# Few-row matmuls and DMA repetition for the bias rows and the cumulative-sum rows

## The diff under test

The bias rows of all 8 heads are made by one matmul with 8 output rows, behind tile 2, and copied once to SBUF. The store to DRAM then reads each head's row 128 times from its one partition, in place of 128 partitions that each hold it. The cumulative sums of all 16 heads are made by one pair of matmuls with 16 output rows, behind tile 5, copied to SBUF by VectorE, stored to DRAM as one row by ScalarE's queue behind tile 6, and read back by GpSimd's queue into all 128 partitions in four loads of four heads, into the two buffers quad (512 KB each). VectorE's segments read SBUF in place of PSUM, and wait for a load at every fourth head.

```diff
-        toep = [sb(f"toep{j}", [P, 512], at=part) for j in range(2)]
+        bias_row = sb("bias_row", [P, 512], at=part)
+        acs_row = sb("acs_row", [P, 512], at=part)
...
-            def toeplitz(h):
+            def bias_rows():
+                pe.wait_ge(relb_loaded, 16)
+                pe.wait_ge(pool_set, 2)
+                nc.tensor.matmul(bank[3][0:HEADS1, :], relb[0:33, :], cst[0:33, C_BUCKET:C_BUCKET + 512],
+                                 start=True, stop=True).then_inc(toep_done, 1)
+
+            def scores(h):
+
                 if h == 0:
-                    pe.wait_ge(relb_loaded, 16)
-                    pe.wait_ge(pool_set, 2)
-                if h >= 2:
-                    pe.wait_ge(toep_copied, h - 1)
-                nc.tensor.matmul(bank[3 + h % 2][:], relb[0:33, h:h + 1].to_broadcast([33, P]),
-                                 cst[0:33, C_BUCKET:C_BUCKET + 512], start=True, stop=True).then_inc(toep_done, 1)
-
-            def scores(h):
-
-                if h == 0:
-                    pe.wait_ge(toep_copied, HEADS1)
+                    pe.wait_ge(toep_copied, 1)
...
-                nc.tensor.matmul(bank[5][:, 48:64], causal[:, 0:P], dta[:, 16:32], start=False,
-                                 stop=True).then_inc(acs_done, 1)
+                nc.tensor.matmul(bank[5][:, 48:64], causal[:, 0:P], dta[:, 16:32], start=False, stop=True)
+                rows = bank[5][0:SSM_H, T:2 * T]
+                nc.tensor.matmul(rows, dta[:, 0:16], causal, start=True, stop=False)
+                nc.tensor.matmul(rows[:, P:T], dta[:, 16:32], causal[:, 0:P], start=False, stop=True
+                                 ).then_inc(acs_done, 1)
...
-            def acs_rows(h):
-
-                if h == 0:
-                    pe.wait_ge(dt_step, 13)
-                else:
-                    pe.wait_ge(seg_done, h)
-                at = T * (h % 2)
-                nc.tensor.matmul(bank[5][:, at:at + T], dta[:, h:h + 1].to_broadcast([P, P]), causal,
-                                 start=True, stop=False)
-                nc.tensor.matmul(bank[5][:, at + P:at + T], dta[:, 16 + h:17 + h].to_broadcast([P, P]),
-                                 causal[:, 0:P], start=False, stop=True).then_inc(acsb_done, 1)
...
-                if 2 <= n < 2 + HEADS1:
-                    toeplitz(n - 2)
+                if n == 2:
+                    bias_rows()
...
-                if 0 <= n - SSM_AT < SSM_H:
-                    acs_rows(n - SSM_AT)
...
-            def toep_copy(h):
-                act.wait_ge(toep_done, h + 1)
-                if h >= 2:
-                    act.wait_ge(toep_out[h % 2], 16 * (h // 2))
-                nc.scalar.activation(toep[h % 2][:], bank[3 + h % 2][:], ACT.Copy).then_inc(toep_copied, 1)
+            def bias_rows_copy():
+                act.wait_ge(toep_done, 1)
+                nc.scalar.activation(bias_row[0:HEADS1, :], bank[3][0:HEADS1, :], ACT.Copy).then_inc(toep_copied, 1)
...
-                if 2 <= n < 2 + HEADS1:
-                    toep_copy(n - 2)
+                if n == 2:
+                    bias_rows_copy()
...
+                if n == 6:
+                    act.wait_ge(acs_rows, 1)
+                    act.dma_start(acs_d.rearrange("a (h t) -> (a h) t", t=T), acs_row[0:SSM_H, 0:T]
+                                  ).then_inc(acs_stored, 16)
...
+            pool.wait_ge(toep_copied, 1)
             for h in range(HEADS1):
 
-                pool.wait_ge(toep_copied, h + 1)
-                pool.dma_start(toep_d[h:h + 1, 0:P * 512].rearrange("a (p n) -> (a p) n", n=512), toep[h % 2][:]
+                pool.dma_start(toep_d[h:h + 1, 0:P * 512].rearrange("a (p n) -> a p n", n=512),
+                               bias_row[h:h + 1, :].unsqueeze(1).to_broadcast([1, P, 512])
                                ).then_inc(toep_out[h % 2], 16)
             for j in range(2):
                 pool.wait_ge(toep_out[j], 16 * (HEADS1 // 2))
             for h in range(HEADS1):
                 skew = toep_d[h:h + 1, P:P + P * 511].rearrange("a (p n) -> (a p) n", n=511)
                 pool.dma_start(bias[:, h, :], skew[:, 0:T]).then_inc(bias_in, 16)
+            pool.wait_ge(acs_stored, 32)
+            for q in range(4):
+                if q >= 2:
+                    pool.wait_ge(seg_done, 4 * q - 4)
+                pool.dma_start(quad[q % 2][:].rearrange("p h t -> p (h t)"),
+                               acs_d[0:1, 4 * T * q:4 * T * (q + 1)].to_broadcast([P, 4 * T])
+                               ).then_inc(acs_loaded[q % 2], 16)
...
             def segments(h):
-                dve.wait_ge(acsb_done, h + 1)
+                if h % 4 == 0:
+                    dve.wait_ge(acs_loaded[h // 4 % 2], 16 * (HEADS1 // 2 + 1 + h // 8))
                 if h >= 2:
                     dve.wait_ge(mt_done, h - 1)
-                b = bank[5][:, T * (h % 2):T * (h % 2) + T]
+                b = quad[h // 4 % 2][:, h % 4, :]
                 nc.vector.tensor_scalar(seg[h % 2][:, 0:T], b, acs[:, h:h + 1], 0.0, ALU.subtract, ALU.min)
                 nc.vector.tensor_scalar(seg[h % 2][:, T:T + P], b[:, P:T], acs[:, 16 + h:17 + h], 0.0,
                                         ALU.subtract, ALU.min).then_inc(seg_done, 1)
...
                 if n == 5:
                     dve.wait_ge(acs_done, 1)
                     dt_op(nc.vector.tensor_copy(acs, bank[5][:, 32:64]))
+                    nc.vector.tensor_copy(acs_row[0:SSM_H, 0:T], bank[5][0:SSM_H, T:2 * T]).then_inc(acs_rows, 1)
```

More of the change, by code:

```diff
@@ L399, in build @@
         bank = [ctx.enter_context(nc.psum_tensor(f"bank{j}", [P, 512], F32)) for j in range(8)]
+        acs_d = nc.dram_tensor("acs", (1, SSM_H * T), F32, kind="Internal").ap()
         toep_d = nc.dram_tensor("toeplitz", (HEADS1, P * 512 + 512), F32, kind="Internal").ap()
@@ L427, in build @@
         cb_done, cb_masked = sem("cb_done"), sem("cb_masked")
-        acsb_done, seg_done, decay_done, mt_done, y_done, y_read, y_gated = (
-            sem("acsb_done"), sem("seg_done"), sem("decay_done"), sem("mt_done"), sem("y_done"),
+        acs_rows, seg_done, decay_done, mt_done, y_done, y_read, y_gated = (
+            sem("acs_rows"), sem("seg_done"), sem("decay_done"), sem("mt_done"), sem("y_done"),
             sem("y_read"), sem("y_gated"))
@@ L471, in build @@
         HEAD_KK, GN_SQ, GN_SUM = 5, 14, 6
+        acs_stored, acs_loaded = s_x[0], toep_out
         weighed, h_raw_done = mix_hi, dt_act
```

## The program it belongs to

```python
def moba_attention(q, k, v, rel_bias):          # 256 tokens are one block, so n_sel == 0
...
        lg_own = (jnp.einsum('bhqd,bhtd->bhqt', qc, k_own) * scale).astype(jnp.float32) \
            + bias_h[:, t5_bucket(rel_own)].astype(jnp.float32)
        lg_own = jnp.where(rel_own >= 0, lg_own, NEG)
        if n_sel == 0:
            p_own = jax.nn.softmax(lg_own, axis=-1).astype(v.dtype)
            return jnp.einsum('bhqt,bhtd->bhqd', p_own, v_own)

def ssd_chunked(x, dt, a, bm, cm):              # L = 128
...
    a_cs = jnp.cumsum((dt * a).reshape(bsz, nc, L, g, hg), axis=2)
...
    seg = a_cs[:, :, :, None] - a_cs[:, :, None, :]
    decay = jnp.exp(jnp.where(causal, seg, -jnp.inf))
    cb = jnp.einsum('bclgn,bcsgn->bclsg', cc, bc)
    y_diag = jnp.einsum('bclsg,bclsgh,bcsghp->bclghp', cb, decay, xc)

def first_block(...):
        h = rms_norm(x, ln_mix_pre[l])
        proj = h @ w_in[l]
        q, k, v, z, xbc, dt_raw = jnp.split(proj, splits, axis=-1)
        attn = moba_attention(q.reshape(shp), k.reshape(shp), v.reshape(shp), rel_bias)
        ssm = mamba2_mixer(z, xbc, dt_raw, ...)
        mixed = jnp.concatenate([attn, ssm], axis=-1) @ w_out[l]
```

## The kernel as it stood

| | |
|---|---|
| time, median of 3 | 3450.74 us (3445.03 to 3453.64) |
| the profiled execution: time | 3449.55 us |
| the profiled execution: span | 3447.8 us |
| mean granted TensorE clock | 0.995 |
| TensorE busy | 3327.2 us (97%) |
| VectorE busy | 2564.5 us (74%) |
| ScalarE busy | 1609.3 us (47%) |
| GpSimd busy | 131.9 us (4%) |
| DMA, mean over the span | 191 GB/s |

### Its profile

The page is one execution under the profiler, slowest core; times in us unless marked ns, Lnnn a source line. Parts: engine busy times, 40 slices in busy tenths (PEclk is TensorE's granted clock), DMA queues, the critical chain, the costliest instruction groups (busy, mean ns, idle before and its releaser), DMA issues.

```text
span 3447.8 us, 68503 instructions
## 1 busy us (share of the span) xinstructions
PE 3327.2 (97%) x24846; PEld 2959.5 (86%) x24846; DVE 2564.5 (74%) x4463; ACT 1609.3 (47%) x2555; POOL 131.9 (4%) x143
## 2 busy tenths in 40 slices
PE   8999999999999999988888999999999999999998
PEld 6888878888888777777777899899999999999998
DVE  6766587776868788776665688877777887777776
ACT  5445554444444555543334522454544545454543
POOL 0000000000000000000000001100001010101000
PEclk9999999999999999999999999999999999999999
DMA  5534545555555544430002545688878788878764
GB/s 194 176 136 163 188 144 177 192 171 191 183 191 184 192 132 141 140 111 9 9 15 86 179 158 175 242 278 282 280 268 286 282 319 265 299 255 304 251 230 158
DMA packets 176239, 658.33 MB, mean 191 GB/s; under 512 B 20080, under 2 KB 28400, under 8 KB 167408
## 3 DMA queue, kind: packets, MB, share of 16 engines
q1 hardware_dynamic: 159744, 559.15, 48.1%
q0 software_dynamic: 16336, 97.03, 7.7%
HBM read 637.99 MB, written 17.04 MB: 190 GB/s over the span
## 4 chain that ended last, share of the span: by engine, by line
PE 82%; DVE 9%; DMA 3%; ACT 3%; issue 2%; ACTq 0%; DVEq 0%; SPq 0%
PE bank L609 47%; PE bank L611 23%; PE bank L1002 5%; DMA raw<-in_v_tab 3%; DVE w_lo L2113 2%; PE bank L1305 2%; DVE hot_row L3088 1%; ACT w_hi L1390 1%; DVE hot_col L3083 1%; DVE proj L2730 1%; PE bank L973 0%; DVE h_tok L3114 0%; PE bank L947 0%; PE bank L1013 0%; DMA gates<-g_stage 0%
## 5 line engine op out<-in xcount | busy, mean ns | idle before, releaser
L609 PE MATMUL bank<-h_two,w_hi 128*128 128x512 f32 (+1 forms) x5360 | 1821.9, 390 | 26.9 <-DVE w_lo L2113 19.2
L611 PE MATMUL bank<-h_two,w_lo 128*128 128x256 f32 (+1 forms) x5360 | 1466.8, 274 | 0.0
L2113 DVE TENSOR_TENSOR w_lo<-raw,w_hi 128x1024 fp32r<-128x1024 f32 (+1 forms) x1054 | 1228.5, 1184 | 232.8 <-ACT w_hi L1390 230.9
L1390 ACT ACTIVATE w_hi<-raw 128x1024 fp32r<-128x1024 f32 (+1 forms) x1054 | 1044.6, 1024 | 459.7 <-PE bank L611 239.9
L609 PEld LDWEIGHTS bank<-h_two,w_hi 128*128 128x128 f32 x5360 | 1006.7, 188 | 217.3 <-issue 19.6
L611 PEld LDWEIGHTS bank<-h_two,w_lo 128*128 128x128 f32 x5360 | 1016.6, 190 | 1.2 <-issue 1.0
L609 PE MATMUL bank<-p_two,w_hi 128*128 128x448 f32 x1792 | 569.9, 376 | 3.1 <-DVE acc L2154 2.4
L611 PE MATMUL bank<-p_two,w_lo 128*128 128x224 f32 x1792 | 475.9, 266 | 0.0
L609 PEld LDWEIGHTS bank<-p_two,w_hi 128*128 128x128 f32 x1792 | 336.2, 188 | 37.4 <-DVE w_lo L2113 6.3
L611 PEld LDWEIGHTS bank<-p_two,w_lo 128*128 128x128 f32 x1792 | 342.2, 191 | 0.0
L1399 ACT ACTIVATE stage<-bank 128x256 f32<-128x256 f32 (+1 forms) x242 | 89.2, 369 | 412.1 <-PE bank L611 412.0
(11 more groups left out here) (417 smaller groups left out, 3261.5 us busy)
## 6 DMA issues: line engine op xcount, KB each, us to landing
raw<-in_u_tab SPq DMA_DIRECT2D x256, 512.0 KB, 5.3
raw<-in_v_tab SPq DMA_DIRECT2D x256, 512.0 KB, 5.4
raw<-in_w_up SPq DMA_DIRECT2D x176, 512.0 KB, 4.2
raw<-in_w_in SPq DMA_DIRECT2D x174, 512.0 KB, 3.7
raw<-in_w_out SPq DMA_DIRECT2D x64, 512.0 KB, 4.1
raw<-in_w_down SPq DMA_DIRECT2D x64, 512.0 KB, 3.5
raw<-in_w_pq SPq DMA_DIRECT2D x32, 512.0 KB, 4.6
gates<-g_stage POOLq DMA_DIRECT2D x14, 896.0 KB, 6.4
```

Of the source, the lines that this page charges most:

```text
L609: first = nc.tensor.matmul(o[:, 0:2 * width].rearrange("p (a t) -> p a t", a=2), wh, pair[:, :, 0:width], start=(k == 0), stop=False)
L611: last = nc.tensor.matmul(o[:, width:2 * width], wl, pair[:, 0, 0:width], start=False, stop=(k == nk - 1))
L1390: nc.scalar.activation(w_hi[c % 2][:, at:end], raw[c % 2][:, at:end], ACT.Copy).then_inc(hi_done, 1)
L2113: nc.vector.tensor_tensor(w_lo[c % 2][:, at:end], raw[c % 2][:, at:end], w_hi[c % 2][:, at:end].bitcast(F32), ALU.subtract).then_inc(lo_do ...
```

## Forecast, written ahead of the run

TensorE was taken to bound the kernel where the change acts: 3450.7 us, less 17.2 us shed by TensorE, plus 1 us given back at VectorE, makes 3434.5 us, range 3426 to 3446.

## Timing with the edit

The edit cost 1.0% of the run time.

The changed kernel takes 3485.6 us (median of 4, 3477.16 to 3486.95), the kernel before 3447.98 us (median of 4 by then, 3445.03 to 3453.64). The ratio is 1.0101, 95% interval 1.0088 to 1.0114: slower by 37.6 us, where 3434.5 us was forecast. The profiled execution took 3484.99 us, its span is 3483.2 us, the mean granted clock 0.987.

A forecast was written before the change was run, and what follows sets the result against it.

The forecast's parts named there:

- TensorE bounds the kernel there, and its small matmuls are on the path: Bias-head and cumulative-sum stretches: TensorE busy throughout at full clock, DMA share 0.59 and 0.44; small matmuls queue between weight tiles.
- One bias head costs 1.06 us, one head of sums 0.65 us, 17.2 us go: TensorE sheds seven bias heads, 7.4 us, and fifteen heads of sums, 9.8 us; in all 17.2 us.
- 1 us given back since VectorE fills up in 45 to 70 us: Stretch shortened to 21.3 us, VectorE's 20.78 us busy plus one more copy nearly fill it; 1 us lost.
- The added transfers land long before their use: Comparable transfers took 2.5 to 5.9 us; sums stored near 75 us, needed near 137; bias needed only at tile 15.
- the strongest way to the other side: One-partition stores and 512 KB loads delay weights over 17 us; 30 us of starving gives 3463 us; chance of slower 0.05.
- The loads of the cumulative sums: Four 512 KB loads, first needed near 137 us; third and fourth have four heads' time ahead, so land early.

## Afterwards

### Why the prediction was wrong

The main cause of the slowdown is the source of the bias stores. After the change, each of eight stores of 256 KB reads one SBUF partition 128 times. They moved at 27.3 GB/s and occupied the sixteen DMA engines for 77 us; the weight loads share these engines and came too late, so that TensorE stood still for 52.4 us. With the same burst of stores to the same places, but read from 128 partitions of a constant table (which leaves out the right bias values), the kernel took 3427.7 us in place of 3485.6. With the right rows, repeated from DRAM in place of from one partition, it took 3426.5 us.

- **"TensorE bounds the kernel there, and its small matmuls are on the path": right.** With the source in 128 partitions TensorE stays busy through 45 to 70 us, and what it sheds arrives at the end.
- **"One bias head costs 1.06 us, one head of sums 0.65 us, 17.2 us go": right, slightly low.** The time from the first bias matmul to the last bias addition, a piece of work behind both parts, was 282.7 us before, 10.0 us less with the sums alone changed (9.8 forecast), and 18.4 less with both parts and the source in 128 partitions, so the bias part freed 8.4 (7.4 forecast). The forecast's 1.06 us for a bias head leaves out what the head adds to its neighbours: in the kernel before, two pairs of weight matmuls with a bias head between them take 1.95 us (56.74 to 58.69), and two pairs without one 0.69, which makes 1.26 us a head. The whole kernel with the bias rows repeated from DRAM took 0.9935 of the time before (0.9918 to 0.9951), some 21 us less.
- **"1 us given back since VectorE fills up in 45 to 70 us": not seen.** With the source in 128 partitions VectorE was busy 21.84 of 25 us there, and TensorE 25.00 of 25.
- **"The added transfers land long before their use": this is the step that failed.** It took the landing times of the old stores and reads, at most 5.9 us, as comparable. But the old stores read 128 partitions and the new ones read one. They took up to 73.0 us. The forecast allowed that the stores might get longer, and put the harm of it at nothing, because the bias is needed only at tile 15. No engine but GpSimd, which reads it back, waited for the bias; the harm came by another way, through the engines that the stores held. The margin itself was gone too: the last store landed at 122.7 us, and the first bias addition comes at 123.9 us when nothing stops TensorE. The forecast named this mechanism as the strongest way to the other side and gave it 0.05 for ending slower, with 30 us of starving; it was the outcome, and larger.
- **The loads of the cumulative sums**, 512 KB each from one row in DRAM, did no harm: with that part alone the kernel took 3432.2 us, ratio 0.9961 (0.9948 to 0.9974).

Where the 59 us between the two sources went, by the first bias addition (182.9 against 123.9 us): TensorE waited 52.4 us for weights (three pauses, the longest 43.2 us). In the pause the granted clock fell to 0.50 (82 to 115 us), the lower of its levels, 1.2 GHz, and it stood there still when TensorE began again: one pair of matmuls takes 0.64 us from start to start there, against 0.35 before the pause. Some 20 pairs ran so, 20 x 0.29 = 5.8 us, an estimate from these steps. 52.4 + 5.8 = 58.2.

Within the main cause two things are told apart. Sixteen neighbouring source partitions needed 24.3 us for the eight stores, sixteen that lie four apart 14.6 us, all 128 needed 11.3: neighbours share a way out of SBUF, and a source that reaches more of these ways is read faster. This is the rule of the Trainium skill, page SBUF — State Buffer, section Door 1: The DMA port swizzle, which gives one port 27.2 GB/s; by that rule, the trace agrees at 27.3 for a source in one partition. And the burst is not a cause by itself, but it doubles the harm: with the one-partition stores issued one behind each tile, the kernel took 3459.2 us. TensorE stood still for 22.1 us there. Why it is half and not another share was not settled; the packets of the stores lasted as long, 2258 ns (median), but the weights got 7.74 MB in 80 us against 2.72 MB in 77 us, and I had expected the stores to pile up and cost as much as in a burst.

### What to carry to other kernels

A transfer is priced by both its ends: before a landing time is carried over from one store to another, see over how many partitions each reads and writes. Repeat a row from DRAM, after one small store, and not from one SBUF partition; here that turned 3485.6 us into 3426.5 us with the same matmuls. A transfer that nobody waits for can still stop the kernel, by the engines that it holds; a high DMA share at few GB/s (here 0.96 at 46) is the sign of it.

### What the runs showed of the hardware

- DMA engines that read a slow source are held by it, and another queue's packets go short: 85.2% of the engines' time went to 2.10 MB of stores, 9.2% to 2.72 MB of weights.
- Reading one SBUF partition repeatedly gave 27.3 GB/s; a row in DRAM read 128 times gave 2.10 MB in 12.1 us, nearly as fast as reading 128 partitions (11.3 us).
- A 4096-byte packet of the stores lasted 2258 ns (median) from one partition, 633 from partitions 0 to 15, 187 from 16 partitions four apart, and 159 from all 128 or from DRAM.
- A matmul with 8 output rows in place of 128 cost nearly the same, 0.96 against 1.05 us for 512 float32 columns in two records.
- After a pause of 43 us TensorE ran at clock 0.50, and its pairs at 0.64 us, for 4.6 us (118.30 to 122.93 us) before it was back at 0.35; after one more pause of 2.01 us it ran two pairs at the high rate and the next five at the low one again.
